# Gate and router columns loaded from GpSimd's queue instead of ScalarE's

## The diff under test

The three loads into `wg` and `wr` are cut into halves of 64 partitions and move from the end of ScalarE's list of transfers to the end of GpSimd's.

```diff
-        gate_loads = [(wg[:, :, :], rows(w_in, 2048, 16)), (wr[:, :, 0:NG], rows(t["w_rg"][0], 0, NG)),
-                        (wr[:, :, NG:NG + NE], rows(t["w_re"][0], 0, NE))]
+        gate_loads = []
+        for dst, src in ((wg[:, :, :], rows(w_in, 2048, 16)), (wr[:, :, 0:NG], rows(t["w_rg"][0], 0, NG)),
+                         (wr[:, :, NG:NG + NE], rows(t["w_re"][0], 0, NE))):
+            gate_loads += [(dst[c:c + 64], src[c:c + 64]) for c in (0, 64)]
...
             for dst, src in misc_loads:
                 gp.dma_start(dst, src).then_inc(ld_misc, 16)
+            for dst, src in gate_loads:
+                gp.dma_start(dst, src).then_inc(ld_gates, 16)
...
             for dst, src in vec1_loads:
                 act.dma_start(dst, src).then_inc(ld_vec1, 16)
-            for dst, src in gate_loads:
-                act.dma_start(dst, src).then_inc(ld_gates, 16)
```

## The program it belongs to

```python
def parallel_mixer_input(x, g_mix, w_in):     # cut from the reference
    h = rms_norm(x, g_mix)                    # 256 x 1024
    p = h @ w_in                              # q, k, v, o, 16 gate columns, gu, gv
def hier_moe(h, w_rg, b_rg, w_re, b_re, ...): # 4 group logits, 32 expert logits
    g_logits = h @ w_rg + b_rg
    e_logits = h @ w_re + b_re
```

## Where the time went without the edit

| | |
|---|---|
| median of three runs | 1408.02 us |
| the profiled execution's own time | 1411.49 us |
| its span in the profile | 1409.7 us |
| TensorE (PE) busy | 1264.6 us, 90% |
| VectorE (DVE) busy | 305.8 us, 22% |
| ScalarE (ACT) busy | 209.9 us, 15% |
| GpSimd (POOL) busy | 17.9 us, 1% |
| mean granted clock of TensorE | 0.946 |

### Its profile

How to read it: one execution, slowest core, us unless ns; L and a number is a source line. 1 busy time by engine, 2 the same in 40 slices (tenths; PEclk the granted TensorE clock), 3 DMA queues, 4 the chain that set the end, 5 groups by cost and what they waited for, 6 DMA issues and landing times.

```text
span 1409.7 us, 11890 instructions
## 1 busy us (share of the span) xinstructions
PE 1264.6 (90%) x4951; PEld 685.6 (49%) x4951; DVE 305.8 (22%) x688; ACT 209.9 (15%) x400; POOL 17.9 (1%) x37
## 2 busy tenths in 40 slices
PE   4999999999999888878877888888999999989998
PEld 3846625776733222233222323236554655438857
DVE  2240125212332000110100001012402251241241
ACT  1112021003121101101010001101111042001140
POOL 3100000000000000000000000000000000000000
PEclk7999999999899989999998999999999999999989
DMA  9944454433343999899999999894010126101300
GB/s 285 289 154 145 157 202 157 141 119 119 119 179 120 384 389 402 374 403 410 376 411 413 401 407 389 365 392 175 13 46 0 41 79 239 60 30 58 119 2 30
DMA packets 66457, 302.94 MB, mean 215 GB/s; under 512 B 6174, under 2 KB 9058, under 8 KB 53858
## 3 DMA queue, kind: packets, MB, share of 16 engines
q1 hardware_dynamic: 61776, 299.77, 54.2%
q0 software_dynamic: 1200, 1.39, 0.9%
q10 hardware_dynamic: 3426, 0.98, 0.3%
HBM read 301.08 MB, written 1.05 MB: 214 GB/s over the span
## 4 chain that ended last, share of the span: by engine, by line
PE 80%; DMA 8%; issue 7%; ACT 2%; DVE 2%; ACTq 1%; DVEq 0%
PE bank L496 76%; DMA ring<-in_w_gate_dram 8%; PE bank L499 4%; ACTq L1144 1%; ACT ar L1149 1%; ACT ring L1149 1%; DVE ring L1414 0%; DVE sm L1636 0%; DVE rs L1437 0%; ACTq L1142 0%; ACT ring L1246 0%; ACT H L1149 0%; DVE H L1422 0%; ACT sd L1149 0%; DVE sm L1418 0%
## 5 line engine op out<-in xcount | busy, mean ns | idle before, releaser
L496 PE MATMUL bank<-ring,ar 128*64 128x512 f32 (+2 forms) x1688 | 410.8, 629 | 93.9 <-issue 87.4
L496 PEld LDWEIGHTS bank<-ring,ar 128*64 128x64 f32 (+1 forms) x1688 | 141.3, 148 | 321.9 <-issue 314.3
L496 PE MATMUL bank<-H,ring 128*128 128x256 f32 (+1 forms) x872 | 245.0, 442 | 6.7 <-DVE H L1422 6.1
L1149 ACT ACTIVATE ar<-bank 128x512 f32<-128x512 f32 (+4 forms) x178 | 101.3, 586 | 921.2 <-PE bank L496 865.8
L496 PEld LDWEIGHTS bank<-H,ring 128*128 128x128 f32 x872 | 168.6, 194 | 80.9 <-issue 61.8
L496 PE MATMUL bank<-ring,H 128*128 128x512 f32 (+1 forms) x512 | 176.6, 505 | 3.9 <-DVE H L1418 3.9
L496 PE MATMUL bank<-ar,ring 128*128 128x256 f32 (+1 forms) x512 | 139.0, 433 | 4.0 <-DVE ar L1613 2.1
L496 PEld LDWEIGHTS bank<-ring,H 128*128 128x128 f32 x512 | 98.0, 192 | 80.4 <-issue 72.4
L496 PEld LDWEIGHTS bank<-ar,ring 128*128 128x128 f32 x512 | 96.9, 190 | 45.4 <-issue 32.2
L1748 DVE COPY ar<-bank 128x512 f32 x32 | 22.1, 692 | 302.3 <-PE bank L499 302.1
L499 PEld LDWEIGHTS bank<-c,ar 128*128 128x128 f32 (+2 forms) x464 | 51.9, 143 | 72.0 <-issue 68.0
(11 more groups left out here) (183 smaller groups left out, 468.4 us busy)
## 6 DMA issues: line engine op xcount, KB each, us to landing
ring<-in_w_gate_dram SPq DMA_DIRECT2D x32, 2048.0 KB, 13.3
ring<-in_w_up_dram SPq DMA_DIRECT2D x32, 2048.0 KB, 17.7
ring<-in_w_down_dram SPq DMA_DIRECT2D x32, 2048.0 KB, 8.8
ring<-in_w_in_dram SPq DMA_DIRECT2D x16, 2048.0 KB, 17.4
ring<-in_w_mod_dram SPq DMA_DIRECT2D x12, 2048.0 KB, 8.0
ring<-in_w_out_dram SPq DMA_DIRECT2D x6, 2048.0 KB, 7.9
ring<-in_w_kv_x_dram SPq DMA_DIRECT2D x4, 2048.0 KB, 8.2
ring<-in_w_q_x_dram SPq DMA_DIRECT2D x2, 2048.0 KB, 7.9
```

The lines of the kernel that those rows point to most:

```text
L496: last[0] = pe.matmul(o, lhsT, rhs, start=start, stop=stop)
L1149: act.activation(dst, src, func, **kw).then_inc(a_drained, 1)
```

## On the chip

The kernel now needs 1.2% more time.

The changed kernel took 1424.68 us, the median of four runs (1419.83 to 1429.03), beside 1407.64 us for the kernel before in four runs (1406.37 to 1408.26). The ratio is 1.0121 with a 95% interval of 1.0083 to 1.016: slower, by 12 to 23 us.

The account below looks back on a forecast made before the run. The prediction took the start to run through ScalarE's issues and, after the change, TensorE's gate group to wait for loads on GpSimd's queue. Its sum was -9.3 + 13 + 1, about +5 us: 1413 us, between 1398 and 1427.

Parts of the forecast that it names:

- ScalarE is freed, and the opening moves forward: Kernel start: ScalarE copies x0 at about 9.7 us, and TensorE wants the gate columns 9.3 us earlier, at about 59.9 us.
- The gate loads become the last thing to land: GpSimd's queue, behind the misc loads: some three batches more, the last landing at 66 to 81 us, likeliest about 73.
- TensorE's lower clock behind the wait: TensorE behind the new wait for the gate loads: working at a lower clock costs about 1 us more.
- Nothing behind gives it back: After the gate group: TensorE works without a gap from there, so the later start is not recovered.
- The prediction's way to the other side: GpSimd's queue: short runs drain far quicker, land by 60 us, keeping 9.3 us: 1399 us; chance of over 0.2% faster 0.32.
- The predicted +5 us: Whole kernel: the sum -9.3 + 13 + 1, about +5 us; chance of slower by over 0.2% 0.56.

## Looking back

### Why the prediction was right in its direction and short in its size

The main cause: the loss is a wait of TensorE, 25.1 us long, in front of the gate group (its matmuls with the 16 gate columns). It waits for six small loads, the halves of the gate and router columns, that GpSimd's queue passes one by one behind its other small loads (the misc loads); the last landed at 81.5 us, where TensorE was ready at 56.4 us. So the gate group started 12.3 us later than before, although TensorE was ready for it 12.9 us earlier, and the lower clock behind the wait added 5.0 us. Two runs show it. With the same loads on the same queue, but the gate group waiting only for the two that hold gate columns, the wait was 10.9 us and the kernel 0.43% slower than before in place of 1.21%. With the gate columns back on ScalarE's queue and the router columns waited for only where the router needs them, there was no wait, and the kernel took 1397.07 us, 0.66% faster than before.

- **ScalarE is freed, and the opening moves forward: right, and more than forecast.** The prediction let TensorE want the gate columns 9.3 us earlier, at 59.9 us. TensorE was ready for them at 56.4 us: the two projections ahead of the gate group started at 42.43 us in place of 55.36 us, 12.9 us earlier. The sum of squares, which needs ScalarE's copies of `x`, started at 12.07 us in place of 21.82 us, 9.75 us earlier; the rest came from shorter matmuls at a higher clock. Before, behind 9.3 us of idling, TensorE ran at a mean granted clock of 0.69 (22 to 31 us) and 0.83 (31 to 48 us); after, without that idle time, at 1.00 (12 to 19 us) and 0.89 (19 to 35 us) in the same work. The sum of squares took 4.17 us in place of 6.09 us, and the first two projections 15.74 us in place of 16.99 us.
- **The gate loads become the last thing to land: right; the step that was mis-sized is when.** The prediction put the last landing at about 73 us, with 66 to 81 us as its bounds, from some three batches that land 25 to 30 us after the misc loads are issued. It came at 81.5 us, just past the late bound. The misc loads ended their issue at 49.0 us (forecast 41 to 51 us; before, 51.3 us). The gate and router loads took 32.5 us behind that: 5.8 us until the first was issued, then 6.0, 5.8, 5.5, 4.1 and 2.8 us between issues, and 2.5 us to land. So the gate group started 12.3 us later than before, not 4 us. There were six steps in place of three, as two halves of 512 runs never went together; but the number of steps is not what cost most of it. With the loads cut into quarters three went together, and four batches brought the gate group's start forward by 2.8 us only (78.78 in place of 81.54 us). The steps between issues were 5.5 to 6.0 us long while weights streamed (385 and 353 GB/s from 60 to 64 and 64 to 68 us), and 4.1 and 2.8 us when little else moved (74 and 22 GB/s from 72 to 76 and 76 to 79 us). That the weights slow these loads fits this, but was not tried.
- **TensorE's lower clock behind the wait: right in sign, 5 us in place of 1 us.** The 1 us was an estimate worked out from no row. From the start of the gate group to the start of the second stretch of projections behind it 63.84 us passed (81.54 to 145.38 us) where 58.89 us did before (69.20 to 128.09 us): 5.0 us. The granted clock was 0.50, the 1.2 GHz level, right behind 25 us of idling. The Trainium skill, page "TensorE: Matmul & The Clock Gate", section "Part 1: The HAM clock gate", says that an idle array falls to half its 2.4 GHz clock; the trace agrees, with 0.50 over the stretch from 81 to 89 us.
- **Nothing behind gives it back: borne out in the medians.** 12.3 + 5.0 = 17.3 us late at 145 us of the run, and 17.0 us between the medians (12 to 23 us). The changed kernel's one profiled execution ended only 8.3 us later than the one before. With the loads in quarters, the profiled execution was 15.4 us late at the same place (143.52 in place of 128.09 us) and ended 17.6 us later (1429.11 in place of 1411.49 us), so the early loss can last to the end.
- **The prediction's way to the other side, that the short runs drain quickly, land by 60 us and leave 1399 us, does not hold here.** A wg half with 512 runs took 5.5 to 5.7 us to land while weights streamed, and the last half took 2.5 us with the other queues quiet. The Trainium skill, page "DMA: Bandwidth & Descriptors", section "Anatomy of one DMA — SWDGE (gpsimd) path", gives such a load a fixed cost of about 2.0 us and its bytes divided by 436e9 per second on top; by that the 32 KB of a wg half would take 2.1 us and the 64 KB of a w_re half 2.2 us, an estimate. The trace is near it in the quiet case (64 KB in 2.5 us), and at more than twice that beside the weights.

So the direction and the wait stood, and the time lay inside the predicted range, near its late end. The predicted +5 us was short of the measured +17 us by two terms: 8.3 us in the start of the gate group (12.3 in place of 4 us) and 4 us in the clock. That the opening came 3.6 us further forward than forecast changed nothing, as the landing alone set the start of the gate group.

The cut into halves was a candidate too. With the six halves left on ScalarE's queue the kernel was 0.68% slower than before; there they held ScalarE in its issues until 22.69 us in place of 19.04 us. In the changed kernel ScalarE is through with its issues at 5.43 us, so this does not act there. What the three uncut loads would take on GpSimd's queue was not tried.

### What to carry to other kernels

Before moving a small load off a busy engine, look at how the queue that takes it moves: read the gaps between its issues and what ended them, and work out how long the load will take behind what is already there and beside the streams that run at that time. Fewer, fuller steps helped little here (2.8 us). Then look at who waits for it: one semaphore for loads that are needed at different times makes the first user wait for the last load, and splitting that wait brought the gate group's start forward by 14.6 us here (66.98 in place of 81.54 us). A wait in front of TensorE cost more than its length here, since the work behind it started at the lower clock: 5.0 us behind 25.1 us of waiting, and 4.8 us behind 10.9 us where the gate group waited only for its own columns.

### What was not expected of the hardware

- GpSimd's queue makes far fewer packets of the same short runs. The 3072 runs of the gate and router loads accounted for 3120 of the 3426 packets on ScalarE's queue (306 are left without them) and 192 on GpSimd's (1392 after 1200). Few packets did not make the queue quick: the 192 went through in six steps, with 2.8 to 6.0 us between issues.
- ScalarE's issue of a transfer can hold the engine for long, and here it came with the runs ahead in its queue: with the two wg halves alone (1024 runs) the issues took 1.47 us, with all six halves (3072 runs) 17.7 us (4.96 to 22.69 us), of which the same two wg halves took 1.44 us.
- The kernel before took 1405.49 us in the median of 20 runs taken beside the experiments, but between 1399.59 and 1416.38 us, where its first four runs lay within 2 us.
